# A sparse mixture whose next expert's tokens are gathered as rows and then turned

**Profiler page.** One profiled execution on the slowest core, in us unless ns is written; L12 is line 12 of the kernel. 1 busy time (PEld: TensorE's weight loads), 2 busy tenths in 40 slices (PEclk: granted clock), 3 DMA queues, 4 the chain that ended last, 5 costly groups with the idle time before them and its releaser, 6 DMA issues. The chain is left out here.

```text
span 2372.3 us, 37468 instructions
## 1 busy us (share of the span) xinstructions
PE 2240.7 (94%) x12335; PEld 1840.1 (78%) x12335; DVE 1847.1 (78%) x2016; ACT 1538.7 (65%) x2044; POOL 45.8 (2%) x56
## 2 busy tenths in 40 slices
PE   7989889998998999999988899999999999999997
PEld 6778567776776899987757688888888888888886
DVE  4655689997757556566667699999999999999996
ACT  4554489996643544456443587777777777777785
POOL 0000000000003000000003000000000000000000
PEclk9999999999998999999998899999999999999999
DMA  8534199997630465556500599999999999999992
GB/s 291 164 112 137 51 364 371 367 370 257 193 105 2 140 188 184 185 176 174 166 1 24 205 360 351 362 347 361 348 356 352 358 351 354 361 347 374 334 374 93
DMA packets 280618, 593.73 MB, mean 250 GB/s; under 512 B 26273, under 2 KB 39489, under 8 KB 280385
## 3 DMA queue, kind: packets, MB, share of 16 engines
q1 hardware_dynamic: 280512, 592.33, 70.3%
HBM read 591.21 MB, written 1.05 MB: 250 GB/s over the span
## 5 line engine op out<-in xcount | busy, mean ns | idle before, releaser
L418 DVE TENSOR_TENSOR ring_lo<-ring,ring_hi 128x1024 fp32r<-128x1024 f32 (+1 forms) x1120 | 1337.7, 1216 | 274.8 <-ACT ring_hi L413 213.7
L413 ACT ACTIVATE ring_hi<-ring 128x1024 fp32r<-128x1024 f32 (+1 forms) x1120 | 1162.8, 1056 | 408.8 <-PE psum L436 387.2
L434 PE MATMUL psum<-ring_hi,xg_hi 128*128 128x512 f32 x896 | 355.3, 397 | 5.9 <-PEq L191 3.5
L436 PE MATMUL psum<-ring_hi,xg_lo 128*128 128x512 f32 x896 | 350.5, 391 | 0.0
L435 PE MATMUL psum<-ring_lo,xg_hi 128*128 128x512 f32 x896 | 349.7, 390 | 0.0
L434 PE MATMUL psum<-ring_hi,xT_hi 128*128 128x512 f32 (+2 forms) x512 | 201.9, 394 | 17.0 <-DVE ring_lo L418 10.7
L434 PEld LDWEIGHTS psum<-ring_hi,xg_hi 128*128 128x128 f32 x896 | 169.0, 189 | 39.8 <-issue 3.7
L436 PE MATMUL psum<-ring_hi,xT_lo 128*128 128x512 f32 (+2 forms) x512 | 198.1, 387 | 0.0
L435 PE MATMUL psum<-ring_lo,xT_hi 128*128 128x512 f32 (+2 forms) x512 | 198.1, 387 | 0.0
L436 PEld LDWEIGHTS psum<-ring_hi,xg_lo 128*128 128x128 f32 x896 | 168.7, 188 | 36.0
L435 PEld LDWEIGHTS psum<-ring_lo,xg_hi 128*128 128x128 f32 x896 | 169.1, 189 | 33.6
(11 more groups left out here) (549 smaller groups left out, 3219.2 us busy)
## 6 DMA issues: line engine op xcount, KB each, us to landing
ring<-in_moe_w_gate_dram SPq DMA_DIRECT2D x224, 512.0 KB, 5.3
ring<-in_moe_w_up_dram SPq DMA_DIRECT2D x224, 512.0 KB, 5.5
ring<-in_moe_w_down_dram SPq DMA_DIRECT2D x224, 512.0 KB, 4.9
ring<-in_w_in_dram SPq DMA_DIRECT2D x76, 512.0 KB, 4.9
ring<-in_w_gate_dram SPq DMA_DIRECT2D x64, 512.0 KB, 5.5
ring<-in_w_up_dram SPq DMA_DIRECT2D x64, 512.0 KB, 5.2
ring<-in_w_down_dram SPq DMA_DIRECT2D x64, 512.0 KB, 5.3
ring<-in_ffn_w_gate_dram SPq DMA_DIRECT2D x28, 512.0 KB, 3.9
```

Source lines behind the costliest of these rows:

```text
L413: sc.activation(raw_view(ring_hi, FINE, num, a, width), raw_view(ring, RAW, num, a, width), ACT.Copy) \
L418: v.tensor_tensor(raw_view(ring_lo, FINE, num, a, width), raw_view(ring, RAW, num, a, width), raw_view(ring_hi, FINE, num, a, width).bitca ...
L434: pe.matmul(out_, lhsT[0], rhs[0], start=start, stop=False)
L436: return pe.matmul(out_, lhsT[1], rhs[0], start=False, stop=stop)
```

**Timings so far.**

- time, median of 3 runs: 2382.86 us (2376.75 to 2383.15)
- time of the profiled execution: 2374.43 us
- its span: 2372.3 us
- PE (TensorE matmul) busy: 2240.7 us, 94%
- PEld (TensorE weight load) busy: 1840.1 us, 78%
- DVE (VectorE) busy: 1847.1 us, 78%
- ACT (ScalarE) busy: 1538.7 us, 65%
- HBM: 250 GB/s over the span

**Task.**

```python
def moe_swiglu(x, router, w_gate, w_up, w_down):
    logits = (x @ router).astype(jnp.float32)
    top_val, top_idx = lax.top_k(logits, TOP_K)
    top_w = jax.nn.softmax(top_val, axis=-1)
    combine = jnp.sum(jax.nn.one_hot(top_idx, N_EXPERTS_2, dtype=jnp.float32) * top_w[..., None], axis=-2)
    out = jnp.zeros_like(x)
    for e in range(N_EXPERTS_2):
        out = out + combine[..., e:e + 1].astype(x.dtype) * swiglu(x, w_gate[e], w_up[e], w_down[e])
    return out
...
    lb_p = jax.nn.softmax(hgrn_lb_logits.astype(jnp.float32), axis=0)
    lower_bounds = jnp.cumsum(lb_p, axis=0) - lb_p[0]
...
    f = lb + (1.0 - lb) * jax.nn.sigmoid(z)
...
    vn = layer_norm(v, ln_g, ln_b).reshape(B, nc, SGU_CHUNK, SGU_GROUPS, SGU_GROUP_CH)
    vm = jnp.einsum('gpq,bnqgc->bnpgc', w_s, vn) + b_s.T[:, :, None]
    return u * vm.reshape(B, S, SGU_WIDTH)
```

**Modification.** The next expert's tokens are gathered in two steps. Halfway through the up product, the dispatch matrix is the stationary operand and the two rounded parts of xn are the moving one, so that the tokens come as rows in two banks; ScalarE copies them to SBUF between two pieces of the down weights. After the up product, eight transposes turn them. The two parts of xn are made once, beside the first expert's gather, which stays as it was. Besides, the softmax of the lower bounds goes from the stage of the gated mixers to that of the layer's large product, the first weight piece of the kernel is split during the first transposes, and two idle counts in the first block's first product are smaller, so that the spatial gating's matmuls and the multiplication behind them come earlier.

```diff
-    def take_early():
-        got = [p for p in to_take[:ws.AHEAD] if isinstance(p, Piece)]
+    def take_early(most=ws.AHEAD):
+        got = [p for p in to_take[:most] if isinstance(p, Piece)]
         for p in got:
...
-    def transposes(jobs, width, dst, scale=None, most=None):
+    def transposes(jobs, width, dst, scale=None, most=None, early=()):
...
             @block.vector
             def _(e):
+                make_los(e, early)
                 for g, group in enumerate(groups):
...
             @block.scalar
             def _(e):
+                make_his(e, early)
                 for g, group in enumerate(groups):
...
-                       flat(dst), scale=gain[:], most=most)
+                       flat(dst), scale=gain[:], most=most, early=take_early(1) if most else ())
...
-            disp, ret = tmp(st, "dispatch", [P, HALVES, P]), tmp(st, "return_p", [P, HALVES, P])
+            disp, ret = tmp(st, "dispatch", [P, HALVES, P], F32R), tmp(st, "return_p", [P, HALVES, P])
+            xn_parts = [t[:].rearrange("p k t -> p (k t)") for t in xT]
+            rows_x = tmp(st, "gathered_rows", [P, D])
+            rows_psum = psum[:, 5 * BANK:7 * BANK]
             retT = tmp(st, "return_pT", [P, HALVES, P], F32R)
             y_hi, y_lo = tmp_split(st, "y", [P, D])
             Y = bank(3, 2)
+            xn_flat = xn[:].rearrange("p h d -> p (h d)")
...
-                        g.inc(gather_rows(xn, disp))
+                        g.inc(gather_rows(xn, disp[:].bitcast(F32)))
                     @block.vector
                     def _(e):
                         d.inc(make_dispatch(disp, 0))
                         e.wait_ge(h.sem, h.at(1))
+                        l.inc(v.tensor_tensor(xn_parts[1], xn_flat, xn_parts[0].bitcast(F32), ALU.subtract))
+                        e.wait_ge(h.sem, h.at(2))
                         l.inc(v.tensor_tensor(xg_lo[:], gathered_psum, xg_hi[:].bitcast(F32), ALU.subtract))
                     @block.scalar
                     def _(e):
+                        h.inc(sc.activation(xn_parts[0], xn_flat, ACT.Copy))
...
                         gate_or_up(1, range(2), i)
+                    if gathers(cur):
+                        e.wait_ge(next_p, cur[0] + 1)
+                        e.wait_ge(added, cur[0] * 2 + 2)
+                        for c in range(2):
+                            for h in range(HALVES):
+                                for m, part in enumerate(xn_parts):
+                                    last = pe.matmul(bank(5 + c), disp[:, h, :], part[:, h * D + c * BANK:h * D + (c + 1) * BANK],
+                                                     start=(h == 0 and m == 0), stop=(h == 1 and m == 1))
+                        last.then_inc(gathered, 1)
...
                         gate_or_up(1, range(2, 4), i)
                         if gathers(cur):
-                            e.wait_ge(next_p, cur[0] + 1)
-                            if C > 1:
-                                e.wait_ge(added, cur[0] * 2 + 2)
-                            elif done is not None:
-                                e.wait_ge(added, done * 2 + 3)
-                            gather_rows(xn, disp).then_inc(gathered, 1)
+                            e.wait_ge(xg_hi_ok, cur[0] * 2 + 1)
+                            for k in range(KT):
+                                last = pe.transpose(gathered_psum[:, k, :], rows_x[:, k * P:(k + 1) * P], ident)
+                            last.then_inc(gathered, 1)
...
                         for k in range(11 if ending(cur, prev) else 8, 12):
+                            if gathers(cur) and k == 10:
+                                e.wait_ge(gathered, cur[0] * 2 + 1)
+                                sc.copy(rows_x[:], rows_psum).then_inc(xg_hi_ok, 1)
                             make_hi(e, group.number(k, i, cur), 1, 1024)
                     if gathers(cur):
                         e.wait_ge(used, count_after(group.number(7, i)))
-                        e.wait_ge(gathered, cur[0] + 1)
+                        e.wait_ge(gathered, cur[0] * 2 + 2)
                         sc.activation(xg_hi[:], gathered_psum, ACT.Copy).then_inc(xg_hi_ok, 1)
...
-                        e.wait_ge(xg_hi_ok, cur[0] + 1)
+                        e.wait_ge(xg_hi_ok, cur[0] * 2 + 2)
                         v.tensor_tensor(xg_lo[:], gathered_psum, xg_hi[:].bitcast(F32), ALU.subtract).then_inc(xg_ok, 1)
...
+        if layer:
+            lb, top = (hg_logits[:, n, :] for n in range(2))
...
+                    if layer:
+                        step(v.tensor_tensor(ex_sum[:], hg_logits[:, 0, :], hg_logits[:, 1, :], ALU.max))
+                        step(v.tensor_tensor(ex[:], hg_logits[:], row_bc(ex_sum[:], [LAYERS]), ALU.subtract), lb_ready)
                     yield from idle(2)
...
-                    yield from idle(2)
+                    yield
+                    if layer:
+                        e.wait_ge(lb_exp.sem, lb_exp.at(1))
+                        step(v.tensor_tensor(ex_sum[:], ex[:, 0, :], ex[:, 1, :], ALU.add))
+                        step(v.reciprocal(ex_sum[:], ex_sum[:]))
+                        step(v.tensor_tensor(lb[:], ex[:, 1, :], ex_sum[:], ALU.mult))
+                        step(v.tensor_scalar(top[:], lb[:], -1.0, 1.0, ALU.mult, ALU.add))
+                    yield
...
+                    if layer:
+                        e.wait_ge(lb_ready.sem, lb_ready.at(1))
+                        lb_exp.inc(sc.activation(ex[:], ex[:], ACT.Exp))
...
-                    if layer:
-                        step(v.tensor_tensor(top[:], hg_logits[:, 0, :], hg_logits[:, 1, :], ALU.max))
-                        step(v.tensor_tensor(ex[:], hg_logits[:], row_bc(top[:], [LAYERS]), ALU.subtract), lb_ready)
...
-                    if layer:
-                        e.wait_ge(lb_exp.sem, lb_exp.at(1))
-                        step(v.tensor_tensor(top[:], ex[:, 0, :], ex[:, 1, :], ALU.add))
-                        step(v.reciprocal(top[:], top[:]))
-                        step(v.tensor_tensor(lb[:], ex[:, 1, :], top[:], ALU.mult))
-                        step(v.tensor_scalar(top[:], lb[:], -1.0, 1.0, ALU.mult, ALU.add))
...
-                    if layer:
-                        e.wait_ge(lb_ready.sem, lb_ready.at(1))
-                        lb_exp.inc(sc.activation(ex[:], ex[:], ACT.Exp))
...
                     turned_q.inc(last)
-                    yield from idle(7)
+                    yield from idle(4)
                     e.wait_ge(normed.sem, normed.at(2))
                     e.wait_ge(q_copied.sem, q_copied.at(2))
...
-                    yield from idle(8)
+                    yield from idle(3)
                     for h in range(HALVES):
```

More of the change, by code:

```diff
@@ L1119, in sparse_experts @@
         names = ("silu_ready", "hidden_rows", "hidden_transposed", "hidden_hi_ready", "hidden_ready",
-                 "next_dispatch", "gathered_or_half_output", "tokens_hi_ready", "tokens_ready",
+                 "next_dispatch", "gathered_or_half_output", "rows_or_tokens_hi", "tokens_ready",
                  "return_dispatch", "dispatch_transposed", "return_ready", "outputs_hi_ready", "outputs_ready",
@@ L1272, in body @@
                         halves = [slice(c * BANK, (c + 1) * BANK) for c in range(2)]
-                        e.wait_ge(gathered, E)
+                        e.wait_ge(gathered, 2 * E - 1)
                         sc.activation(y_hi[:, halves[0]], Y[:, halves[0]], ACT.Copy).then_inc(y_hi_ok, 1)
@@ L2059, in hybrid_mixers @@
                     sums2, root2 = tmp(prep, "ss_final", [P, HALVES]), tmp(prep, "root_final", [P, HALVES])
+                if layer:
+                    ex, ex_sum = tmp(prep, "lb_exp", [P, LAYERS, MH * HD]), tmp(prep, "lb_sum", [P, MH * HD])
+                lb_ready, lb_exp = S("bounds_max_ready"), S("bounds_exp")
                 xss, xrt, rinv = (tmp(prep, n, [P, HALVES]) for n in ("ss", "rms", "rinv"))
@@ L2482, in hybrid_mixers @@
             ab, mn = (tmp(short, n, [P, HALVES, MH * GLA_DK]) for n in ("gabs", "gmin"))
-            lb, top = (tmp(short, n, [P, MH * HD]) for n in ("lower_bound", "lb_max"))
-            ex = tmp(short, "lb_exp", [P, LAYERS, MH * HD])
             sg = tmp(short, "sigmoid", [P, HALVES, MH * HD])
@@ L2487, in hybrid_mixers @@
                 "transposed", "rank_copied", "keys_ready", "router_ready", "gate_abs", "gate_log"))
-            sig, one_more, soft, sg_ok, lb_ready, lb_exp, f_ready, flog_ready, copied, zeroed = (S(n) for n in (
-                "gates_ready", "gates_plus_one", "gates_log", "sigmoid_ready", "bounds_max_ready", "bounds_exp", "forget_ready",
+            sig, one_more, soft, sg_ok, f_ready, flog_ready, copied, zeroed = (S(n) for n in (
+                "gates_ready", "gates_plus_one", "gates_log", "sigmoid_ready", "forget_ready",
                 "forget_log", "bank_copied_act", "zeros_written"))
```

**Predicted.** TensorE was taken to set the second mixture's pace. Gather -4.9, gating -2.1, bounds -3.0 and first piece 0 to +0.3 us were summed to -9.7: 2382.9 - 9.7 = 2373 us, range 2366 to 2380.

**After the run.** Change in run time: -0.29%.

The changed kernel took 2369.9 us, the median of 20 runs (2365.0 to 2377.13), beside 2377.69 us of the kernel before in 20 runs. The ratio is 0.9971, with a 95% interval of 0.9964 to 0.9979: 5.0 to 8.6 us less, 6.9 in the middle. The time lies in the range forecast, 2366 to 2380 us around 2373 us, but the forecast change of 9.7 us is larger than the interval allows. The outcome held likeliest, faster by over 0.3%, was missed by a hair: the gain is 0.29%, and the interval lies on both sides of the bound.

What follows compares the result with a forecast made beforehand.

Steps and rivals of the forecast that it cites:

- The outcome held likeliest: Whole kernel: faster than the kernel before by over 0.3%, chance 0.70; within 0.3% had 0.26, slower 0.04.
- The gather: Seven expert boundaries of the second mixture: row matmuls and transposes replace 16 float32 matmuls, net -4.9 us.
- The 0.1 us taken off at each boundary: Second mixture's expert boundaries: allowance because rows are gathered just when the dispatch matrix is done, 0.1 us each.
- Splitting xn into two parts: Beside the first expert's gather: rounding xn into two parts runs alongside it and is free.
- The copy and the later splits: Expert boundaries: row copy delays last down pieces, VectorE falls behind, TensorE stalls 2 us each; 14 us lost, 2387 us.
- The bounds: Gated mixers' stage: moving the lower bounds' operations under the layer's first product gives -3.0 us.
- The first weight piece: Kernel's start: early split starts TensorE about 2 us sooner but runs into the ninth piece; 0, perhaps +0.3 us.
- The spatial gating: End of the first product: eight VectorE operations, 2.15 us before attention, run inside the product instead; -2.1 us.

**Why the prediction's range held the time, though its sum was too large.**

The main cause of the gain is that TensorE, which the second mixture keeps full (123.25 of 124 us), spends 0.79 us less at each of the seven experts' boundaries: 5.5 us. With the new gather alone the kernel took 2370.92 us beside 2375.82 us, with all but the gather 2376.03 us, and with the eight transposes of a boundary doubled the gain was gone, at 2374.78 us.

- *The gather, forecast at 4.9 us: the cause was right, the size a little small, and its parts agreed by luck.* The forecast set 3.76 us for the 16 float32 matmuls against 1.8 us for the row matmuls and 1.15 us for the transposes. Only the 1.8 us comes from distances from start to start; the other two are durations of the weight loads, which run on into the next work. From start to start the old matmuls took 3.49 us, the rows take 1.90 us and the transposes 0.79 us. The difference, 0.80 us, is the 0.8 us of the forecast only because the errors of 0.27, 0.1 and 0.36 us cancel. The 0.1 us taken off at each boundary for the dispatch matrix was not lost: the matrix was ready 0.17 us before the first row matmul, and TensorE lost 0.06 us there, which the 1.90 us hold. The Trainium skill bears on the old cost: "FP8 and Floating Point Precision", section "TensorE Precision Notes", says that a true float32 product takes four passes through the array, and "TensorE: Matmul & The Clock Gate", section "Back-to-back issue gap", gives N/2.4 + 2.5 ns at the full clock as the gap of an isolated matmul of N columns, and some 81 ns for 128 columns in a stream of weight loads and matmuls. An estimate by the isolated gap is 4 x 56 = 224 ns for one float32 matmul of 128 columns, and the trace agrees: 3.49 us / 16 = 218 ns, in two records each. With the 81 ns of a stream it would be 324 ns, with which the trace does not agree.

- *Splitting xn into two parts, put at nothing: right.* The two operations ended at 1324.67 us, while the first expert's gather held TensorE until 1327.9 us.

- *The copy and the later splits, feared as the way to 2387 us: no cost.* The rows' copy ended 1.5 us before its reader, and TensorE's wait for VectorE's update of x stayed at 4.5 us in all.

- *The bounds, forecast at 3.0 us: wrong, the largest miss.* The failed step is the sentence that moving them under the large product gives 3.0 us, which priced the place they left and not the place they went to. The place left, the stage of the gated mixers, became 3.5 us shorter, counted from the stage's start to the last of VectorE's operations in it (11.83 to 8.33 us). A part of that can be the clock: in the trace before TensorE's granted clock was 0.50, that is 1.2 GHz, from 1222 to 1226 us, in that stage, and in a variant with the bounds moved and as low a clock in the stage (0.50 from 1231 to 1235 us) it took 9.26 us, 2.6 us less than before. But the place they went to, between pieces of the compression (a small product of 128x256 matmuls beside the large one), became 2.9 us longer (18.32 to 21.18 us). There a piece keeps TensorE busy for 1.4 us, while VectorE needs 1.2 us for the piece's split alone and has reductions to do besides, so VectorE sets the pace, and 2.9 us of operations on it are 2.9 us. With the same operations laid between pieces of 2.7 us, where VectorE waited up to 1.5 us for each, that stretch took 18.33 us again. Its length is not the clock's doing: with the transposes doubled, the clock was 1.00 all through it, and it took 21.22 us. By these two stretches the bounds brought between -0.3 and 0.6 us. It stays open closer than that: counted on from the stage's start to the second mixture's routing, the four traces with the bounds moved are 2.6 to 4.9 us shorter than the two without, and the low stretches of the clock fall at different places in them. The times do not settle it either: with the bounds between the longer pieces the kernel took 2367.90 us, a ratio of 0.9965 (0.9954 to 0.9975), and the change's 0.9971 lies within.

- *The first weight piece, forecast at nothing, with 0.3 us of cost allowed for in the sum: wrong, some 0.7 us of gain.* The failed step is that the early start "runs into the ninth piece, whose DMA is waited for until 39.86". That wait was ScalarE's. TensorE still had earlier pieces to use when the ninth came; its own trace before has no wait from 25 to 60 us, and it passed the ninth piece's readiness without stopping. Started 2.3 us sooner, it did run dry and waited 1.97 us. At the product's last copy on ScalarE 1.39 us was left (107.42 to 106.03 us), but about half of that is the clock, which was 0.50 from 20 to 24 us in the trace before: with the new gather alone, which starts the product as before but at a clock of 1.00, that copy came at 106.72 us, 0.7 us behind the changed kernel. The gain isn't safe either: in the variant with the bounds between longer pieces the ninth piece came 0.7 us later, TensorE waited 2.72 us, the clock fell to 0.50 behind that wait, and the last copy came at 108.34 us, later than before.

- *The spatial gating, forecast at 2.1 us: a third of it, 0.7 us.* The failed step is that the 2.15 us vanish whole once they run inside the product. From ScalarE's last copy of the product to attention's first matmul it took 2.82 us before (107.42 to 110.24) and 2.16 us after (106.03 to 108.19); the traces of all variants have one of these two numbers, 2.82 us with the old idle counts and 2.16 us with the new. The 2.15 us of gating did leave the end, but with them in front, the split of the next piece (1.22 us), which used to run ahead of the product's end, slid behind it and holds back VectorE's last copy. What follows up to attention's first reduction, 1.17 to 2.12 us in the six traces, goes with the clock: it is 1.17 us where the clock was 1.00.

The terms as the traces show them are 5.5 + 0.7 + 0.7 us and, by the two stretches, -0.3 to 0.6 us for the bounds, 6.6 to 7.5 us; the runs show 6.9 us (5.0 to 8.6) by the ratio. The forecast of 9.7 us was too large because the bounds gave 2.4 to 3.3 us and the gating 1.4 us less than forecast; the first piece and the gather gave 1.6 us more, which hid a part of it. The time of 2369.9 us itself is below the forecast of 2373 us because the kernel before took 2377.69 us in these runs, and not the 2382.86 us that the forecast started from: a start 5.2 us too high hid a gain that was too large, and that the time came so near is partly luck.

**What to carry to other kernels.**

Work that is moved off a critical stretch has to be priced twice, where it leaves and where it lands; the place it lands in is judged by the slack of the engine that does it, piece by piece, and not by the stage's average. A wait that the trace puts down to one engine says nothing of the engine that sets the pace: before counting on a stall, look whether the pacing engine itself ever stops there. Two stretches of different traces compare only at the same granted clock: half of the 1.39 us that the first piece seemed to bring was a clock of 0.50 in the trace before. And where an engine is full, a change of the number format and of the operand that moves can win time at once, here 0.8 of 3.5 us, as long as the copy that it needs has a place behind other work.

**What the runs showed that was not expected.**

The spread of the times of one kernel goes with TensorE's mean granted clock. Over the 20 runs of the changed kernel (clock, us; the three lowest and three of the highest, one of the five at 0.978):

```
0.972 2376.48   0.972 2377.13   0.974 2374.93
0.978 2371.61   0.979 2367.82   0.980 2365.00
```

In the profiled executions the clock stood at 2.4 GHz but for short stretches at 1.2 GHz, and where those fell differed between them. A straight line through the 20 runs gives 1.4 us for each 0.001 of mean clock (correlation -0.95), so most of the spread of 12 us, more than the change brings, goes with the clock, and a difference of spans between two single executions says little. In 33 runs of the kernel before the tie is looser, 0.6 us for each 0.001 (correlation -0.55). The profile of the kernel with the transposes doubled, at a clock of 0.983, fits in: it has the shortest span of all, 2361.1 us, though by its runs that kernel is slower than the changed one.

The reciprocal was dear: 1.75 us for 128x256 on VectorE, where a multiplication of the same size took 0.42 us.
